# A fourth record of pages, VectorE's key preparation in the attention slots, and the state steps in the solver's levels and two chunks

**Trace summary.** The page is one execution under the profiler, slowest core; times in us unless marked ns, Lnnn a source line. Parts: engine busy times, 40 slices in busy tenths (PEclk is TensorE's granted clock), DMA queues, the critical chain, the costliest instruction groups (busy, mean ns, idle before and its releaser), DMA issues.

```text
span 1907.6 us, 30695 instructions
## 1 busy us (share of the span) xinstructions
PE 1773.9 (93%) x11846; PEld 1472.7 (77%) x11846; DVE 634.8 (33%) x1250; ACT 315.3 (17%) x617; POOL 76.4 (4%) x99
## 2 busy tenths in 40 slices
PE   6999999778989999999999999987698999999995
PEld 5888887547877888888888888865486878888884
DVE  3111137556463321111211112565655612311122
ACT  1111002423100311110011100134221023111100
POOL 0000000003100000000000000000030010000000
PEclk9999999888999999999999999989899999999998
DMA  5444543461346635444434455427403474344431
GB/s 202 151 138 177 196 164 131 135 200 47 117 156 225 217 133 172 139 147 155 154 133 144 142 210 198 152 80 199 146 26 142 174 272 148 133 137 149 170 126 79
DMA packets 70641, 291.58 MB, mean 153 GB/s; under 512 B 8209, under 2 KB 41170, under 8 KB 41730
## 3 DMA queue, kind: packets, MB, share of 16 engines
q1 hardware_dynamic: 63938, 246.57, 37.8%
q0 software_dynamic: 6448, 42.20, 6.0%
q10 hardware_dynamic: 144, 1.32, 0.2%
HBM read 281.47 MB, written 8.59 MB: 152 GB/s over the span
## 4 chain that ended last, share of the span: by engine, by line
PE 83%; DVE 8%; SPq 4%; issue 2%; ACT 1%; DMA 1%; DVEq 0%; POOL 0%; ACTq 0%; POOLq 0%
PE bank L363 79%; SPq L432 3%; PE bank L872 3%; DVE arena L1443 2%; PE bank L366 1%; ACT arena L1200 1%; DVE arena L1480 1%; DVE ring_a L1573 1%; DMA ring_c<-in_blocks 0%; DVE ring_a L1443 0%; DVE hT L1452 0%; DVE sq L1443 0%; SPq L428 0%; DVE hT L1443 0%; DVE arena L1452 0%
## 5 line engine op out<-in xcount | busy, mean ns | idle before, releaser
L363 PE MATMUL bank<-hT,ring_a 128*128 128x264 f32 x2816 | 629.5, 387 | 18.6 <-DVEq L97 18.1
L363 PEld LDWEIGHTS bank<-hT,ring_a 128*128 128x128 f32 x2816 | 535.9, 190 | 110.8 <-issue 19.0
L363 PE MATMUL bank<-arena,ring_b 128*128 128x264 f32 x1408 | 314.3, 386 | 5.1 <-DVE arena L1507 5.1
L363 PEld LDWEIGHTS bank<-arena,ring_b 128*128 128x128 f32 x1408 | 267.2, 190 | 52.3 <-issue 6.8
L363 PE MATMUL bank<-arena 64*64 64x64 f32 (+5 forms) x3856 | 203.7, 281 | 32.3 <-DVE arena L1443 14.4
L363 PEld LDWEIGHTS bank<-arena 64*64 64x64 f32 (+3 forms) x3856 | 156.0, 133 | 72.2 <-issue 60.3
L363 PE MATMUL bank<-hT,ring_c 128*128 128x264 f32 x832 | 194.9, 392 | 11.9 <-DVE hT L1443 5.4
L363 PEld LDWEIGHTS bank<-hT,ring_c 128*128 128x128 f32 x832 | 158.2, 192 | 46.3 <-issue 8.4
L363 PE MATMUL bank<-arena,ring_c 128*128 128x264 f32 (+1 forms) x768 | 174.0, 385 | 1.2 <-ACT arena L1200 1.2
L363 PEld LDWEIGHTS bank<-arena,ring_c 128*128 128x128 f32 x768 | 144.9, 190 | 28.5 <-issue 5.0
L1200 ACT ACTIVATE arena<-bank 128x512 f32<-128x512 f32 (+5 forms) x220 | 95.4, 433 | 308.5 <-PE bank L363 259.0
(11 more groups left out here) (143 smaller groups left out, 1045.0 us busy)
## 6 DMA issues: line engine op xcount, KB each, us to landing
ring_a<-in_ffn_gu SPq DMA_DIRECT2D x88, 1024.0 KB, 4.9
ring_c<-in_blocks SPq DMA_DIRECT2D x58, 1024.0 KB, 4.9
ring_b<-in_ffn_down SPq DMA_DIRECT2D x32, 1408.0 KB, 6.1
arena<-in_pages SPq DMA_DIRECT2D x192, 144.0 KB, 2.5
arena<-in_mem_k POOLq DMA_DIRECT2D x8, 1024.0 KB, 8.0
arena<-in_mem_v POOLq DMA_DIRECT2D x8, 1024.0 KB, 5.7
ring_c<-in_pages SPq DMA_DIRECT2D x48, 144.0 KB, 2.4
ring_b<-in_mem_k SPq DMA_DIRECT2D x4, 1024.0 KB, 5.8
```

The source lines that it names most:

```text
L363: return nc.tensor.matmul(out, lhsT, rhs, start=start, stop=stop)
```

**Timings so far.**

| what | before |
|---|---|
| median of 3 runs | 1913.0 us (1912.82 to 1913.82) |
| the profiled execution | 1909.16 us, its span 1907.6 us |
| PE busy | 1773.9 us (93%) |
| VectorE busy | 634.8 us (33%) |
| ScalarE busy | 315.3 us (17%) |
| GpSimd busy | 76.4 us (4%) |
| first layer, 328 to 346 us: PE, VectorE busy | 12.82, 15.96 us |
| 346 to 418 us (attention): PE, VectorE busy | 52.04, 38.18 us |
| 418 to 436 us: PE, VectorE busy | 14.65, 10.63 us |
| 456 to 488 us (levels): PE, VectorE, GpSimd busy | 31.94, 15.48, 11.38 us |
| 488 to 516 us (chunks): PE, VectorE busy | 27.23, 9.82 us |
| VectorE begins the score maximum of samples 4, 5 | at 389.20, 397.83 us |

**Reference program.**

```python
def trunk(x, pos, ...):
    for l in range(2):
        x = x + 0.5 * swiglu_ffn(rmsnorm(x, ...), ...)
        proj = rmsnorm(x, ...) @ w_in[l]
        o_rwkv, wkv_last = rwkv7_mix(...)          # state S: (batch, head, 64, 64)
        q_lat, q_rope, c_kv, k_rope = mla_project(...)
        o_lat = attend(l, q_lat, q_rope, c_kv, k_rope)
        x = x + concat([o_rwkv, o_lat @ w_uv]) @ w_out[l]
        x = x + memory_cross_attend(rmsnorm(x, ...), mem_k[l], mem_v[l], ...)
        x = x + 0.5 * swiglu_ffn(rmsnorm(x, ...), ...)

kk = heads(k * k_k); kk = kk / max(norm(kk), 1e-12)      # in rwkv7_mix
k = k * (1.0 + (a - 1.0) * k_a); b = kk * a
def step(S, inp):
    S_kk = einsum('bhvk,bhk->bhv', S, kk_t)
    S = S * w_t[:, :, None, :] - S_kk[..., None] * b_t[:, :, None, :] + v_t[..., None] * k_t[:, :, None, :]
    return S, einsum('bhvk,bhk->bhv', S, r_t)

ckv_past = cache_ckv[l, page_table].reshape(8, 2048, 128)   # attend, sample rows
kr_past = cache_krope[l, page_table].reshape(8, 2048, 32)
```

**Patch.**

- Samples use four records of pages instead of three. The fourth lies in the feed-forward ring (`ring_a`) and in the small weights (`small`), both free by then; its last four pages wait until the latent queries have been made. A sample from the fifth on waits for the values of the sample four before it.
- For that, the sample state `S` is loaded only when all values of the attention have been taken, and the inverse norms `w2` move from `ring_a` to `sq`.
- The reciprocals of the key norms, the decay's logarithm and scans, the keys and the samples' vectors, which VectorE made ahead of the attention or in its first two slots, are spread over slots 0 to 6 (`prepare`). The samples' vectors are turned in slot 7 instead of slot 2.
- State steps 0 to 4 stand one in each level of the solver, 5 and 6 in the first chunk, 7 and 8 in the second; before, steps 0 to 6 lay in and behind the attention, 7 in the first chunk and 8 in the second.

```diff
 SP_PAGES = 16
-RECORDS = 3
+RECORDS = 4
 LAG = 0
...
         S = r.take(32, HD)
-        w2 = Region(r.tensor, r.at, r.end).take(NJ, NT)
         St = r.take(32, HD)
-        r = Region(sq[:].rearrange("p k n -> p (k n)"), 3 * NT, KD * NT)
-        lora = r.take(NT)
+        r = Region(sq[:].rearrange("p k n -> p (k n)"), 0, KD * NT)
+        w2 = r.take(NJ, NT)
         sv = r.take(NJ, 6, NS)
...
         so = r.take(32)
+        lora = Region(r.tensor, r.at, r.end).take(NT)
         so_tok = r.take(NJ * P)
...
                 return record[b % RECORDS][:, 4 * g:4 * g + 4, :]
-            home = ring_c[:].rearrange("p s n -> p (s n)") if g < 3 else hT[:].rearrange("p k n -> p (k n)")
+            if b % RECORDS == 2:
+                home = ring_c[:].rearrange("p s n -> p (s n)") if g < 3 else hT[:].rearrange("p k n -> p (k n)")
+            else:
+                home = ring_a[:].rearrange("p u g k n -> p (u g k n)") if g < 3 else small[:]
             at = 4 * REC * (g if g < 3 else 0)
...
                         for b in range(2, NS):
-                            sp.wait_ge(*(signal("pv_ready").at(b - 2) if b > 2 else signal("proj_ready").at(18)))
+                            sp.wait_ge(*(signal("pv_ready").at(b - 3) if b > 3 else signal("proj_ready").at(18)))
                             sp.sem_inc(signal("record_free").sem, 1)
...
                             for j, page in enumerate(numbers):
+                                if b == 3 and j == 12:
+                                    sp.wait_ge(*signal("qlat_ready").at(H))
+                                    sp.sem_inc(signal("record_free").sem, 1)
                                 signal(f"past_loaded{b % RECORDS}").by(
                                     sp.dma_start(pages(b, j // 4)[:, j % 4, :], t["pages"][layer, page]))
-                        sp.wait_ge(*signal("pv_ready").at(6))
+                        sp.wait_ge(*signal("pv_ready").at(7))
                         sp.sem_inc(signal("record_free").sem, 1)
...
                            signal("kr_ready").at(1))
-                signal("state_loaded").by(
-                    pool.dma_start(S, t["state_wkv"][layer].rearrange("b h (a v) k -> (b h a) v k", a=2)))
                 stored.by(pool.dma_start(t["o_ckv"][layer], ckv))
...
                     pool.dma_start(svv, vec_dram[5].rearrange("b (g v) -> (b g) v", v=32)))
+                wait_apart(pool, signal("pv_ready").at(NS))
+                signal("state_loaded").by(
+                    pool.dma_start(S, t["state_wkv"][layer].rearrange("b h (a v) k -> (b h a) v k", a=2)))
                 wait_apart(pool, stored.at(3))
...
-            def keep_warm(times):
+            def keep_warm(times, n=7):
                 for _ in range(times):
-                    mm(bank[7][:, 0:NT], ones[:], con[:, 0:NT])
+                    mm(bank[n][:, 0:NT], ones[:], con[:, 0:NT])
...
-                    early = JS if b % RECORDS < 2 else SP_PAGES
-                    wait_apart(pe, signal(f"past_loaded{b % RECORDS}").at(early + SP_PAGES * (b // RECORDS)))
+                    wait_apart(pe, signal(f"past_loaded{b % RECORDS}").at(JS * (b // RECORDS + 1)))
                     if b:
...
                         scores(b)
+                    if b == NS - 1:
+                        turn_vectors()
                     if m < units:
...
                         prompt_values(m - 1)
-                    if m == 2:
-                        turn_vectors()
                     if b == 6:
...
                 signal("stats_turned").by(tp(bank[2][0:NS, P:2 * P], s_sum))
-                keep_warm(4)
+                keep_warm(4, 6)
                 wait_apart(pe, signal("s_weights").at(1))
...
                         shares(b)
+                    if b == NS - 1:
+                        act.wait_ge(*signal("sv_turned").at(1))
+                        run(sv_tok[0:6 * NS, :], bank[7][0:6 * NS, 0:512], done="sv_tok_ready")
                     if 0 < m <= units:
...
                         latents(m - 1)
-                    if m == 0:
+                    if m == 4:
+                        root(w2.rearrange("p a b -> p (a b)"))
+                    if m == 5:
                         act.wait_ge(*signal("logw_ready").at(1))
                         run(sv[:, :, 1, :], logw[:, :, SEQ:NT], ACT.Exp, "sv_decay")
-                        root(w2.rearrange("p a b -> p (a b)"))
-                    if m == 2:
-                        act.wait_ge(*signal("sv_turned").at(1))
-                        run(sv_tok[0:6 * NS, :], bank[7][0:6 * NS, 0:512], done="sv_tok_ready")
                 act.wait_ge(*signal("s_gaps").at(1))
...
                             ts(w2[:, i, :], bank[6 + i % 2][:, 0:NT], 1e-24, ALU.max, done="kk_norm_out")
-                    if 9 <= n < 13:
-                        i = n - 9
-                        chain(nc.vector.reciprocal(w2[:, i, :], w2[:, i, :]),
-                              signal("inverse_ready") if i == NJ - 1 else None)
                     if n + 6 < 18:
                         evict(n + 6)
-                dve.wait_ge(*signal("decay_ready").at(1))
-                ts(flat(logw), flat(w1), -DECAY_C, ALU.mult, done="logw_ready")
-                for j in range(NJ):
-                    chain(nc.vector.tensor_tensor_scan(cum[:, j, :], c("keep"), logw[:, j, 0:SEQ], 0.0,
-                                                       ALU.mult, ALU.add))
                 dve.wait_ge(*signal("ckv_turned").at(1))
...
                     tt(qr[:, g, :], qr[:, g, :], diff, ALU.add, "qr_ready")
-                dve.wait_ge(*signal("iclr_ready").at(1))
-                for j in range(NJ):
-                    ts(w1[:, j, :], iclr[:, j, :], -1.0, ALU.add, v("k_a", j), ALU.mult)
                 dve.wait_ge(*signal("qs_ready").at(1))
...
-                def key_vectors():
-                    dve.wait_ge(*signal("root_ready").at(signal("inverse_ready").count["layer"]))
-                    tt(flat(kk), flat(kk), flat(w2), ALU.mult)
-                    stt(flat(kc), flat(w1), 1.0, flat(kc), ALU.add, ALU.mult)
-
-                def sample_vectors():
-                    tt(flat(iclr), flat(iclr), flat(kk), ALU.mult)
-                    for n, src in ((2, kc), (3, kk), (4, iclr), (5, vv)):
-                        copy(sv[:, :, n, :], src[:, :, SEQ:NT])
-                    dve.wait_ge(*signal("sv_decay").at(1))
-                    copy(sv[:, :, 0, :], rr[:, :, SEQ:NT], "sv_ready")
-
-                steps = {4: (0,), 5: (1,), 6: (2, 3)}
+                def prepare(m):
+
+                    if m < NJ:
+                        chain(nc.vector.reciprocal(w2[:, m, :], w2[:, m, :]),
+                              signal("inverse_ready") if m == NJ - 1 else None)
+                    if m == 4:
+                        dve.wait_ge(*signal("decay_ready").at(1))
+                        ts(flat(logw), flat(w1), -DECAY_C, ALU.mult, done="logw_ready")
+                        for j in range(NJ):
+                            chain(nc.vector.tensor_tensor_scan(cum[:, j, :], c("keep"), logw[:, j, 0:SEQ], 0.0,
+                                                               ALU.mult, ALU.add))
+                    if m == 5:
+                        dve.wait_ge(*signal("iclr_ready").at(1))
+                        for j in range(NJ):
+                            ts(w1[:, j, :], iclr[:, j, :], -1.0, ALU.add, v("k_a", j), ALU.mult)
+                        dve.wait_ge(*signal("root_ready").at(signal("inverse_ready").count["layer"]))
+                        tt(flat(kk), flat(kk), flat(w2), ALU.mult)
+                        stt(flat(kc), flat(w1), 1.0, flat(kc), ALU.add, ALU.mult)
+                    if m == 6:
+                        tt(flat(iclr), flat(iclr), flat(kk), ALU.mult)
+                        for n, src in ((2, kc), (3, kk), (4, iclr), (5, vv)):
+                            copy(sv[:, :, n, :], src[:, :, SEQ:NT])
+                        dve.wait_ge(*signal("sv_decay").at(1))
+                        copy(sv[:, :, 0, :], rr[:, :, SEQ:NT], "sv_ready")
+
                 units = len(UNITS)
...
                         normalise(m)
-                    if m == 0:
-                        key_vectors()
-                    if m == 1:
-                        sample_vectors()
-                    for n in steps.get(m, ()):
-                        step_samples(n)
+                    prepare(m)
                     if b == 6:
...
-                step_samples(4)
                 dve.wait_ge(*signal("stats_turned").at(1))
...
                 copy(olat[:, :, SEQ:NT], bank[0][:, 0:NS * H].rearrange("p (b h) -> p h b", b=NS), "sample_out")
-                for n in (5, 6):
-                    step_samples(n)
...
                         tt(flat(XT[T]), flat(XT[T]), bank[3 * T + 2][:, 0:512], ALU.subtract, "xt_out")
+                    step_samples(n - 1)
                     if n < 5:
...
                     if n < 2:
```

(3 more changed lines are left out.)

**Estimate beforehand.** The prediction took the attention slot itself, no longer the page queue, to bind. Per layer, 9 us for the stage plus 0.6 less 4.7 for state steps gave 4.9, about 10 in two layers: 1903 us, range 1894 to 1911.

**Outcome.** Run time went down by 0.76%.

The change made the kernel faster: 1898.86 us as the median of five executions (1892.34 to 1913.24) against 1913.82 us before (1912.82 to 1915.17), a ratio of 0.9924 with a 95% interval of 0.9896 to 0.9953, so by 0.8%. The five executions of the changed kernel lie 21 us apart and those of before 2 us. The profiled execution is the slowest of the five, 1913.24 us with a span of 1911.7 us, 4.1 us more than the profiled execution of before; so its rows show the gain and also what can take it back.

What follows compares the result with a forecast made beforehand.

Steps and rivals of the forecast that it cites:

- What bound the slots: Attention slots: with a fourth record the page queue runs two samples ahead, so pages no longer bind; the slot itself does.
- The start of the attention: Ahead of the attention: reciprocals, scans and iclr step leave VectorE's chain; 2.5 us earlier, from PE's wait of 2.93.
- The first two slots: Attention slots 1 and 2: they lose their key work, about 3 us each.
- the last: Last attention slot: it loses its wait of some 4 us.
- The work moved into the later slots: Attention slots 4 to 6: added scans, key products and one pair of table loads cost about 4 us.
- the stage as a whole: Attention with its start: estimated gain of 9 us a layer.
- The 0.6 us for the two steps: In front of the recurrence: two state steps leave, giving only 0.6 us as the output projection ends nearly as late.
- The price of the steps in the solver: Solver levels: state steps meet GpSimd's masks, PE has some slack; cost counted as 2.5 us.
- The price in the chunks: Two chunks: each 2.29 us state step overruns the 1.35 us idle time before the next product; cost 2.2 us.
- The strongest way to the other side: Contention holds state steps at over twice their length, moved key work lengthens slots; gains vanish, 1918 us; slower 0.07.

**Why the prediction was right, and where its steps missed.**

The prediction said 1903 us, 1894 to 1911, and faster; the kernel takes 1898.9 us, 15 less than before where about 10 less had been forecast. In a second set of five executions it took 1903.5 us, 7 less than before on the same chip.

**The main cause.** The kernel became faster because VectorE's key preparation left the chain ahead of the attention. Its reciprocals, scans and iclr step stood between the projections and the first scores; without them the first sample's maximum came 5.3 us sooner in the profiled execution (97.2 us after the mixer's first block load instead of 102.5, mean of two layers). With the key work alone put back the kernel took 1918.3 us beside 1903.5 for the changed one on the same chip and 1910.8 for the one before; nothing of the gain was left. The eight slots gave another 3.6 us a layer (66.4 instead of 70.0). The state steps in the solver and the chunks took a good part of it back: with those steps left out the kernel took 1887.5 us, 16 less than the changed one. With the steps moved alone, the key work and the page waits being as before, the kernel took 1925.4 us beside 1913.3 for the one before, so this part of the change was a loss of 12 us. The profiled execution itself, the slowest, gained nothing: the stretches from the first block load to the fourth chunk's copy take 526.7 us in its two layers and 523.9 before. With PE kept busy in the chunks by idle products they take 508.8, and the kernel 1896.2 us. The changed kernel's executions near 1892 us were not profiled.

**What bound the slots: right in kind, wrong in what freed them.** The prediction said that the pages ceased to set the end because a fourth record lets the queue run further ahead. The pages did cease to bind: those of sample 7 are issued 16 us before its score maximum. But with the page loads waiting as for three records the kernel took 1903.8 us, as much as the changed one, and its slots were no longer; only in the second layer did PE wait for the pages of sample 7, for 1.57 us. The queue had been late before because its fourth sample waits for the first values, and those stood behind the key work: its pages were issued 109.4 us after the mixer's first block load, and with the three-record waits and the key work moved 103.1 us after it. Either part alone frees the slots: 64 to 66 us with three-record waits, 65 to 66 with the key work back; with both undone 68, and PE waiting again for the pages of samples 6 and 7 (1.83 and 1.30 us). The prediction added the two up as one sum of the stage and so could not see that one of them was spare.

**The start of the attention: the term was mis-sized.** The prediction took 2.5 us from the 2.93 us that PE waited for VectorE; 5.3 were measured. The price was read at one wait. Behind that wait PE's query products had the next queue on VectorE: the scans held up the rotation of the queries, and the iclr step the copies that the first scores wait for. These copies, before and after the change:

```profile
344.81 0.98 DVE L1455 COPY arena<-bank 32x64 f32<-32x64 f32 x4
```

```profile
340.46 0.98 DVE L1462 COPY arena<-bank 32x64 f32<-32x64 f32 x4 [1.78 <-PE bank L366]
```

Before, VectorE comes to them without idle time, so its own queue sets their start; after, it waits 1.78 us for PE. With the key work alone put back the attention began 103 us after the mixer's first block load again.

**The slots: two terms right, one too small.** The first two slots were to lose 6 us and lost 5.3 and 6.2; the last was to lose 4 and lost 3.3 and 3.8. The work moved into the later slots was to cost 4 us, and the stretch from sample 2 to sample 6 grew by 5.7, of which 1.3 us goes with a granted clock of 0.81 in one slot. So the slots gave 3.6 us instead of some 6, and the stage as a whole, 9 us forecast (its terms add up to 8.5), gave 8.4 and 9.5 us in the two layers of the profiled execution. The sum was right by errors that cancelled, which was luck. The 0.6 us for the two steps that left the place in front of the recurrence can't be seen: that stretch took 17.1 and 16.1 us before, 16.3 and 16.7 after, and 14.2 in another execution.

**The price of the steps in the solver: nearly right.** Forecast were 2.5 us a layer; the solver took 55.9 us instead of 52.5, 3.4 more, and 53.0 with the steps left out. About 1 us of the first layer's loss lies ahead of the first step. The steps themselves cost in two places. Behind step 2 VectorE gets to the solver's next subtraction 1.7 to 1.8 us late, as the step and the small product behind it, 1.64 us beside GpSimd's masks, outlast PE's slack. At the solver's end, where the prediction did not look, step 4 runs until the first chunk's copy, which begins 2.37 us behind VectorE's last solver work instead of 0.97; the solver ends 1.1 us later by it. Steps 0, 1 and 3 cost next to nothing.

**The price in the chunks: right for the wait, missed for the clock.** Forecast were 2.2 us for two steps that outlast an idle time, though the prediction's own figures give twice 2.29 less 1.35, that is 1.9. With the clock whole the four copies span 22.2 us instead of 20.4, 1.8 more. But in the profiled execution they span 27.4 us, since PE was busy for only 5.84 of 8.40 us in the first chunk, and its granted clock then dropped from 2.4 to 1.2 GHz (0.52 of full speed in the next 11.8 us). That is 5.2 us more, a term that the prediction did not have. That the idle time does it, and not the steps themselves, is what giving PE idle products to do shows: with VectorE's work unchanged the clock stayed at 1.00 in both layers, the chunks took 22.2 us, and the kernel 1896.2 us with four executions within 4.3 us. The evidence is strong but small: without such products the clock stayed whole in two passages of ten, so two passages of two could be chance (some 1 in 25 by these counts, an estimate), and the added products stood at the solver's end as well as in the chunks. The Trainium skill, in "TensorE: Matmul & The Clock Gate", section "Part 1: The HAM clock gate", says that the gate's default is the throttled state and activity of the PE releases it, and gives an idle state of 1.2 GHz and a busy one of 2.4 GHz. The trace agrees, with 0.50 to 0.52 of full speed in the slow stretches of two profiles and 1.00 behind them.

**Why executions scatter.** Each profile has two passages through the chunks, one a layer. In the ten passages with the steps in them and no idle products added the clock fell in eight (27.1 to 27.5 us) and stayed in two (22.2 and 22.3); in six passages without the steps or with PE kept busy it never fell. Two falls make 10 us of the 21 between the fastest and the slowest execution of the changed kernel. Part of the rest goes with the clock in other places: over its ten executions the changed kernel's mean granted clock runs from 0.971 in the slowest to 0.983 in the fastest, and in the attention the stretch from sample 2 to sample 3 took 9.1 us in four passages at a clock of 0.81 and 7.9 us in six at 1.00. What takes the clock down there no run isolated, and it stays open. Nor is scatter the changed kernel's alone: twenty executions of the kernel before on one chip spread over 11 us (1906.87 to 1917.84).

**The strongest way to the other side** was to be contention that holds each state step at over twice its length. It did not come about: each step kept its 2.29 us, and GpSimd paid. Its two masks took 5.02 us instead of 2.79 before, longer by 2.23, almost exactly one step. The Trainium skill, in "SBUF — State Buffer", section "Who interferes with whom", states that a VectorE instruction with two SBUF inputs contends with a GpSimd instruction that reads SBUF, that the pair of ports they share is an exclusive lock, and that the order of issue decides who waits. The trace agrees on both sides: the step at 455.41 came 0.09 us ahead of the masks and lost nothing, and the small product behind the step, which came while a mask was running, took 1.64 us instead of 0.69. The row sum, with one SBUF input, left the masks at 2.51 us and so disturbed nothing. What this cost the solver differed: the delay behind step 0 was made up one level later, that behind step 2 was not (1.7 to 1.8 us).

**What to carry to other kernels.**

When a stage seems bound by a queue of loads, look at what lets the queue start as well as at its rate: here the queue was late since its fourth load waited for a product that stood behind unrelated vector work, and with that work moved a further buffer brought nothing that showed in the time. Price work moved off a chain at every wait behind it, not at the first one only. Work moved so that another engine has to wait for it costs that wait and can cost the waiting engine's clock as well; here a few idle products in the gap kept the clock whole, and four executions lay within 4.3 us instead of five within 17 or 21. Try each part of a change alone: here one part, moved by itself, made the kernel 12 us slower.

**What was not expected of the hardware.**

Short pauses were enough to take PE's clock down: in the stretch ahead of the fall PE was still busy for 8.64 of 10.20 us and then 5.84 of 8.40 us, with no single wait above 2.1 us in the timeline, and the lower level held for some 12 us (491.6 to 503.4 us at 0.52). The same pauses left the clock whole in two of ten passages, one of them with a wait of 2.11 us and PE busy for 11.48 of 14.90 us from the first copy to the third.
